# A streaming encoder step: the sample state turned in the preparation, the RWKV chain entered between evacuations, one FoX weight split a step later

### What does this kernel compute?

```python
def _fox_attention(q, k_all, v_all, d_q, d_all, qpos, kpos):       # 8 heads of 64
    s = einsum('bqhd,bkhd->bhqk', q, k_all) * scale + d_q - d_k
    p = softmax(where(mask, s, -inf)); return einsum('bhqk,bkhd->bqhd', p, v_all)

def _rwkv7_scan(r, w, k, v, kk, a, s0):                            # 8 heads, state 64 x 64 [value x key]
    def step(S, xs):
        rt, wt, kt, vt, kkt, at = xs
        sa = einsum('bhvk,bhk->bhv', S, -kkt)
        S = S * wt[:, :, None, :] + sa[..., None] * (kkt * at)[:, :, None, :] + vt[..., None] * kt[:, :, None, :]
        return S, einsum('bhvk,bhk->bhv', S, rt)
```

### What was edited?

Three steps are moved; no operation is added or taken away.

1. PE turns the sample's state behind the second sums of the preparation instead of behind stage 10, and DVE copies it behind the bonus product, ahead of the drain that releases stage 1. DVE waits there for the turned state.
2. DVE evacuates only group 0 of stage 10 before it scales chunk 0; group 1 is evacuated behind chunk 0's scaling, group 2 behind chunk 1's, and `rw_free` is counted after that.
3. In FoX the second weight split stands in step 9 instead of step 8.

```diff
@@ -1065,6 +1065,11 @@
                         gate(q0 + 1, 1, it=it)
                         pe.wait_ge(rw_in, g * 2 + 2)
                         sums(W_RAW[:, 2, :]).then_inc(rw_sum, 1)
+                        halves = (slice(0, 64), slice(64, 128))
+                        eye = const("stack")[:, 0:64]
+                        for r in halves:
+                            ins = mm(PS[r, 5, 256:320], ST[r, 11, :], eye[r], start=True, stop=True)
+                        ins.then_inc(rw_state, 1)
                         both(q0 + 2, it)
 
                         def three(gr, bank, at, step, pairs):
@@ -1146,11 +1151,6 @@
                             for gr in range(3):
                                 stage(s, gr)
 
-                        halves = (slice(0, 64), slice(64, 128))
-                        eye = const("stack")[:, 0:64]
-                        for r in halves:
-                            ins = mm(PS[r, 5, 256:320], ST[r, 11, :], eye[r], start=True, stop=True)
-                        ins.then_inc(rw_state, 1)
                         for c in range(9):
                             gr, cc = divmod(c, 3)
                             if cc == 0:
@@ -1948,8 +1948,8 @@
                             fox_max(k)
                         if k >= 1:
                             fox_norm(k - 1)
-                        if k in (3, 8):
-                            late_split(3 * it + k // 8)
+                        if k in (3, 9):
+                            late_split(3 * it + k // 9)
                         if (it, k) == (0, 3):
 
                             dve.wait_ge(est_free, l * 12 + 16)
@@ -2144,6 +2144,8 @@
                         for s in range(2):
                             c = slice(s * (TP // 2), (s + 1) * (TP // 2))
                             tt(BON[:, c], PS[:, 2 + 2 * s, 0:TP // 2], Vx[:, c], ALU.mult)
+                        dve.wait_ge(rw_state, g * 10 + 1)
+                        copy(ST[:, 8, :], PS[:, 5, 256:320]).then_inc(rw_chain, 1)
                         dve.drain()
                         for gr in range(3):
                             dve.sem_inc(rw_ev[gr], 1)
@@ -2199,18 +2201,19 @@
 
                         if (it, p) == (0, 0):
                             dve.wait_ge(lo_stored, 16 * (l * 4 + 4))
-                        for s in range(1, 11):
+                        for s in range(1, 10):
                             for gr in range(3):
                                 evac(s, gr)
-
-                        dve.wait_ge(rw_state, g * 10 + 1)
-                        copy(ST[:, 8, :], PS[:, 5, 256:320]).then_inc(rw_chain, 1)
-                        dve.drain().then_inc(rw_free, 1)
+                        evac(10, 0)
                         for c in range(9):
                             dve.wait_ge(rw_state, g * 10 + c + 2)
                             to = c + 1 if c < 7 else c + 2
                             ts(ST[:, to, :], PS[:, 2 * (c // 3) + c % 3 % 2, 0:CHUNK], DCOL[:, c:c + 1], None, ALU.mult) \
                                 .then_inc(rw_chain, 1)
+                            if c < 2:
+                                evac(10, c + 1)
+                            if c == 1:
+                                dve.drain().then_inc(rw_free, 1)
                             if c % 3 == 2:
                                 evac(11, c // 3)
                         dve.sem_inc(rp_y, 1)
```

### What does the profiler show before the change?

One profiled execution on the slowest core, in us unless ns is written; L12 is line 12 of the kernel. 1 busy time (PEld: TensorE's weight loads), 2 busy tenths in 40 slices (PEclk: granted clock), 3 DMA queues, 4 the chain that ended last, 5 costly groups with the idle time before them and its releaser, 6 DMA issues.

```text
span 3006.7 us, 63127 instructions
## 1 busy us (share of the span) xinstructions
PE 2861.5 (95%) x26468; PEld 2644.9 (88%) x26468; DVE 1637.3 (54%) x3027; ACT 746.2 (25%) x1789; POOL 243.6 (8%) x423
## 2 busy tenths in 40 slices
PE   7999999999999989999989999999999999899998
PEld 6877788999999789999988777799999997899998
DVE  4444554666674356664364445546666633566633
ACT  1133333323233330000112333342222323200001
POOL 1111111000000100000001211120000000000000
PEclk9999999999999999999989998899999999999999
DMA  4443345222163223332224434362222531233331
GB/s 123 125 131 99 98 130 138 83 79 73 39 185 98 60 80 89 87 88 86 78 78 134 114 96 121 98 161 72 78 62 65 175 98 43 85 88 88 87 86 62
DMA packets 420762, 290.26 MB, mean 97 GB/s; under 512 B 38544, under 2 KB 386352, under 8 KB 420352
## 3 DMA queue, kind: packets, MB, share of 16 engines
q1 hardware_dynamic: 398496, 228.64, 27.3%
q0 software_dynamic: 21984, 57.59, 6.0%
HBM read 232.12 MB, written 54.07 MB: 95 GB/s over the span
## 4 chain that ended last, share of the span: by engine, by line
PE 81%; DVE 9%; ACT 3%; DVEq 3%; issue 2%; DMA 2%; ACTq 0%; SPq 0%
PE PS L714 33%; PE PS L781 10%; PE PS L1077 7%; PE PS L1019 7%; PE PS L692 4%; PE PS L946 2%; PE PS L1226 2%; DMA U<-gate_scratch 2%; ACT U L1333 1%; PE PS L657 1%; PE PS L1056 1%; PE PS L863 1%; PE PS L828 1%; ACT U L1336 1%; PE PS L730 1%
## 5 line engine op out<-in xcount | busy, mean ns | idle before, releaser
L714 PE MATMUL PS<-U_r,WHI 128*128 128x272 f32 x2656 | 475.4, 290 | 18.0 <-DVEq L1833 9.2
L1336 ACT COPY U<-PS 128x272 f32<-128x272 f32 (+9 forms) x756 | 263.3, 372 | 752.4 <-PE PS L1077 140.0
L1822 DVE CAST WHI<-ring 128x1024 fp32r<-128x1024 f32 (+1 forms) x240 | 164.2, 684 | 512.4 <-PE PS L714 379.2
L714 PEld LDWEIGHTS PS<-U_r,WHI 128*128 128x128 f32 x2656 | 387.2, 189 | 23.3 <-DVEq L2250 10.8
L714 PE MATMUL PS<-brT_r,WHI 128*128 128x272 f32 x1728 | 357.5, 288 | 0.0
L714 PE MATMUL PS<-U_r,WLO 128*128 128x272 f32 x1696 | 351.2, 289 | 0.0
L714 PE MATMUL PS<-hT_r,WHI 128*128 128x272 f32 x1696 | 351.1, 289 | 0.0
L1832 DVE TENSOR_TENSOR WLO<-ring,WHI 128x1024 fp32r<-128x1024 f32 (+1 forms) x240 | 289.8, 1208 | 19.0 <-issue 0.9
L781 PE MATMUL PS<-U_r,WHI 128*128 128x272 f32 x832 | 268.2, 322 | 15.8 <-ACT U L1336 15.7
L714 PE MATMUL PS<-brT_r,WLO 128*128 128x272 f32 x1344 | 278.2, 288 | 0.0
L714 PEld LDWEIGHTS PS<-brT_r,WHI 128*128 128x128 f32 x1728 | 271.7, 188 | 0.2
(11 more groups left out here) (328 smaller groups left out, 4470.6 us busy)
## 6 DMA issues: line engine op xcount, KB each, us to landing
ring<-in_w_in_dram SPq DMA_DIRECT2D x126, 512.0 KB, 4.2
ring<-in_w_ffn_in_dram SPq DMA_DIRECT2D x88, 512.0 KB, 3.8
ring<-in_w_ffn_out_dram SPq DMA_DIRECT2D x32, 448.0 KB, 3.7
proj_scratch<-U POOLq DMA_DIRECT2D x104, 136.0 KB, 2.0
U<-proj_scratch SPq DMA_DIRECT2D x48, 272.0 KB, 4.4
ring<-in_w_branch_dram SPq DMA_DIRECT2D x48, 256.0 KB, 3.3
gate_scratch<-U POOLq DMA_DIRECT2D x88, 136.0 KB, 3.1
U<-gate_scratch SPq DMA_DIRECT2D x44, 272.0 KB, 2.9
```

Source lines behind the costliest of these rows:

```text
L714: ins = mm(PS[:, 2 * q + h, 0:HT], w, half(x, h), start=(first and k == 0 and n == 0), stop=(last and k == kn - 1 and n == len(terms) - 1))
L1336: return act.copy(out, in_)
L1822: copy(hi, src)
```

### How fast was the old version?

| what | value |
|---|---|
| times of the runs, us | 3005.76, 3007.36, 15319.49 |
| median | 3007.36 us |
| the profiled execution's own time | 3008.48 us |
| its span, first to last instruction | 3006.7 us |
| mean granted TensorE clock | 0.979 |
| busy: PE, DVE, ACT | 95%, 54%, 25% of the span |

### Did it help?

The kernel now needs 0.57% less time.

The changed kernel took 2993.81 us in the median of six runs (2978.28 to 2999.11), beside 3009.75 us of the kernel before; the ratio is 0.9943 with a 95% interval of 0.9916 to 0.9970. That is 17 us less (9 to 25): under the 2% that one measurement of this kernel tells, but clear of zero by its interval. The profiled execution took 2988.06 us, its span 2986.3. In a second measurement the same kernel came to 2999.73 us beside 3009.07, ratio 0.9957 (0.9939 to 0.9974), 13 us less (8 to 18).

A forecast was written before the change was run, and what follows sets the result against it. The prediction took PE, busy 95% of the span, as the bound. It summed 6.7 + 7.4 - 1.2 = 12.9 us off the profiled 3008.48 to 2995.6, set the forecast at 2995 us, and gave 2990 to 3002 as the 8-in-10 range.

The forecast's parts named there:

- FoX, 6.7 us off: In FoX, iterations 1 to 3 of both layers: six PE waits of 1.12 us for ACT go, 6.7 us off.
- the way back: In FoX, PE's 1.12 us wait traced through ACT's copy, exponential and DVE's maximum of tile 9 to the step 8 split.
- The chain's head, 0.92 us a pair: At the state chain's start, chunk 1 is scaled 0.92 us earlier in each of eight pairs, 7.4 us off.
- rival (b): At the chain's start, PE's order, not DVE's, sets chunk 2: 8 x 0.5 us less gain, 2999 us; chance 0.10.
- The turn, 0.15 us a pair: In the preparation, PE's four moved passes cost 0.15 us in each of eight pairs, 1.2 us on (bounds 1.0 and 4.3).
- DVE's new wait: In the preparation, DVE's wait for the turned state is already met; stage 1's release comes 0.35 us later, under cover.
- the later loads: Release of the next pair's loads comes 1.0 us later on SP's queue, with some 6 us of cover: cost 0.
- Rival (c): TensorE's clock falls more often, in the differential stage too, and the kernel ends slower: 18 us on, 3014; chance 0.03.
- (d): Shorter PE pauses save the clock fall in layer 1's first pair and three more: 5.2 us, 2990; chance 0.09.
- The signs that it named: Prediction wrong if PE's idle time falls by much less than 14 us or the differential stage lengthens over 2 us a layer.
- 2947 us: Whole kernel: faster by over 2% would be under this time, called more than half of PE's idle time; chance 0.01.
- the sum as written: Whole kernel: the forecast as summed, with its own range 2991 to 2999 for clock falls that shift; chance 0.70.

The follow-up runs named there:

- FoX-only kernel: Against the kernel before, only the second weight split in FoX moved from step 8 to step 9, RWKV as before; 2998.07 us, ratio 0.9962.

### Why was the prediction right, point by point?

- **Forecast 2995 us, measured 2993.8 and 2999.7.** The direction and the range hold. That the first median lies 1.2 us beside the forecast is partly luck: the sum held a term that was too small by 2.2 to 2.5 us, and the first measurement had a differential stage of 164.3 us in its profiled execution and the second had none.
- **FoX, 6.7 us off: right.** Six waits of 1.12 us went, no other took their place, and every step of the way back (maximum, exponential, copy, unit half) is in the changed kernel's timeline within 0.05 us of the sum. From start to start each gave 1.18, so 7.1 us in all. The cover of 2.7 us for the normalisation of tile 9 was 2.8.
- **The chain's head, 0.92 us a pair: right.** 0.93 in the first pair, and at chunk 1 the same within 0.03 in the others. Chunk 1 is scaled with no wait noted, so DVE's queue sets it and PE's order doesn't, and rival (b) is out; group 2's evacuation is hidden beside stage 11, since chunk 3 is scaled 4.51 us behind group 0's evacuation (579.48) and before 5.45 (580.86), and the whole 0.93 us arrive at the centring of the outputs. In the changed kernel, group 0's evacuation to the centring is 586.64 - 574.97 = 11.67 us, before 588.01 - 575.41 = 12.60.
- **The turn, 0.15 us a pair: mis-sized.** It measured 0.46 us, near the upper bound of 0.53 and not at the lower. The step that failed is "They stand among other fp32 passes and are nearest to the first": the sums' passes are over 128 rows, the turn's over 64, and 0.34 us is paid once between them, most likely for that change. Eight pairs pay 3.7 us and not 1.2 (3.4 by the pair's period). With it the sum is 6.7 + 7.4 - 3.7 = 10.4 us; from start to start it is 7.1 for FoX and 8 x 0.51 = 4.1 for the pairs, 11.2.
- **DVE's new wait, the later loads: right at nothing.** The prediction had the release of stage 1 come 0.35 us later. The split behind it starts 1.27 us behind the bonus product (612.71, 613.98) and before 1.12 (614.09, 615.21), so it is some 0.15 us, and PE was later still. SP's eleven issues ended at 584.9, its ring load began at 588.86, when DVE had yet to start its preparation at 594.0.
- **The clock, rivals (c) and (d).** Rival (c) as a slower kernel didn't come, though the FoX stage of layer 1 got falls in both of the changed kernel's profiles (mean clock 0.97 against 0.99 before). The fall in the chain of the earlier trace rows is in neither, which is as (d) had it, and saved 0.9 us in that pair. But its reason isn't shown: the FoX-only kernel makes the same pause of 1.32 us in that pair, and its granted clock stays at 1.00 (from 2050 to 2075). The one differential stage of 164.3 us didn't come again. All 13 runs of the changed kernel have a mean of 2994.6 us, with a standard error of 2.0, and before's 51 (one of them left out, at 15319) 3008.4: 13.8 us, 3.4 more than the rows give by waits, which is less than twice the error. The kernels with the FoX part scatter more (28 us between the slowest and fastest of 12 runs, against 16 of before's 28), and the clocks of the runs go with it.
- **The signs that it named.** PE's idle time fell from 145.2 us to 133.7 and 134.8 in the two profiles, by 11.5 and 10.4 us, and not by the 14 of the prediction. Of the chain's 0.93 us only 0.62 show as idle time of PE, 1.15 us before (1.00 and 0.15) and 0.53 now (0.16 and 0.37); the gain from start to start is there all the same, so idle time was the coarser sign. The differential stage of layer 0 was longer by 1.6 and 1.8 us, that of layer 1 shorter by 15.3 and longer by 2.0, at the bound of 2.
- **A slip.** 2947 us is 60 us under the kernel before, which is less than half of PE's idle time of 145 us and not more. The chance of 0.01 doesn't hang on it.
- The chances put 0.70 on the sum as written. The sum as the runs correct it (2997 to 2999 by the rows) lies inside that case's own range, 2991 to 2999, at its edge.

### What carries over to other kernels?

Where an engine works through a queue with a serial chain at its end, put the chain's first link ahead of whatever of the queue its second doesn't need: 0.93 us of each head went that way without an operation less. A small step that is taken out of an idle place and put into a full one can cost more than its own passes, above all between passes of another shape; here the same turn was free in PE's pause behind the first product and cost 0.46 us among dense matmuls. And when the effect is 0.3% and single executions scatter by as much, take what went and came from the timeline, measured from start to start, and compare repeated runs at the same mean clock to see whether they agree.

### What did the runs show of the hardware that was not expected?

- Between four fp32 passes over 128 rows and a dense stream of 128x272 matmuls, four passes over 64x64 cost 0.46 us; eight cost 0.58. So 0.34 of it is paid once, most likely for the change of shape. Among passes over 64x64 the same four cost 0.12.
- The differential stage's time follows TensorE's granted clock, and the clock nearly always falls in it: 164.3 us at 1.00 in one of 20 stages, 175 to 182 at 0.90 to 0.94 in the others. One such stage makes a single execution 15 us (0.5%) shorter.
- The same pause of 1.32 us in the chain was followed by a fall of the clock to 0.50 in the kernel before and by none in the FoX-only kernel.
- Over the runs of one kernel the time follows the mean granted clock: among before's 46 runs with a clock on record, a thousandth more goes with about 2 us less.
